# Setup loads in another order, and the first norm's weights turned by the PE

### What does this kernel compute?

```python
def _rmsnorm(x, g):
    y = xf * lax.rsqrt(jnp.mean(xf * xf, axis=-1, keepdims=True) + RMS_EPS)
    return y * g

# pooling mixer: group g has window POOL_WINDOWS[g]
mean = (cs[hi] - cs[lo]) / cnt
outs.append(mean - u)                       # u = _rmsnorm(h, norm_mix)
y = einsum('btgc,gcd->btgd', p, pool_w) * pool_scale
h = h + y
```

### What does the change do?

The table of pool bands is loaded in three parts, one for each kind, each with its own semaphore. The vector `norm_mix` is loaded as eight rows of 128, turned to columns by one PE transposition into bank 7 and copied to SBUF by VectorE, in place of a load that wrote four bytes per descriptor. The identity and these rows come right behind the first band, then tile 1, the second band, `pool_scale`, and the pool weights in two halves. VectorE makes the band of tile 1 before it scales the weights, and scales half of the weights on either side of the low part of tile 0. In the unrolled steps ScalarE squares the tile two ahead before it rounds the pooled tile.

```diff
--- before.py
+++ after.py
@@ -206,6 +206,7 @@
         pw_hi = sb("pw_hi", [P, KD, GD], f32r, phase1)
         pw_lo = sb("pw_lo", [P, KD, GD], f32r, phase1)
         nmix = sb("nmix", [P, KD], f32, phase1)
+        nmix_rows = sb("nmix_rows", [KD, P], f32, phase1)
         pscale = sb("pscale", [P, D], f32, phase1)
         nffn = sb("nffn", [P, D], f32, phase1)
         rw = sb("rw", [P, KD, NE], f32, phase1)
@@ -313,8 +314,12 @@
             return bank[:, b:b + 2, :].rearrange("p a b -> p (a b)")
 
 
-        loaded_pool = sem("loaded_pool")
-        loaded_pw = sem("loaded_pw")
+        loaded_kind0 = sem("loaded_kind0")
+        loaded_kind1 = sem("loaded_kind1")
+        loaded_nmix = sem("loaded_nmix")
+        nmix_turned = sem("nmix_turned")
+        nmix_out = sem("nmix_out")
+        loaded_pw = [sem(f"loaded_pw{i}") for i in range(2)]
         loaded_c = sem("loaded_c")
         loaded_h = [sem(f"loaded_h{s}") for s in range(4)]
         stored_h = [sem(f"stored_h{s}") for s in range(2)]
@@ -448,16 +453,25 @@
 
             sp.dma_start(h_in[0:META, 0, :], meta_tokens).then_inc(loaded_h[0], 16)
             sp.dma_start(h_in[META:P, 0, :], x2[0:P - META, :]).then_inc(loaded_h[0], 16)
-            sp.dma_start(cst[:, 0:POOL_COLS], consts[:, 0:POOL_COLS]).then_inc(loaded_pool, 16)
-            sp.dma_start(pw[:], pool_w[0].rearrange("g (k p) d -> p (g k) d", p=P)).then_inc(loaded_pw, 16)
-            sp.dma_start(pscale[:], pool_scale[0].partition_broadcast(P)).then_inc(loaded_pw, 16)
-            with nc.allow_non_contiguous_dma(reason="a column of 128 channels per chunk"):
-                sp.dma_start(nmix[:], norm_mix[0].rearrange("(k p) -> p k", p=P)).then_inc(loaded_pw, 16)
+            def load_kind(kind, done):
+
+                at = slice(kind * G * P, (kind + 1) * G * P)
+                sp.dma_start(cst[:, at], consts[:, at]).then_inc(done, 16)
+
+            load_kind(0, loaded_kind0)
+            sp.dma_start(ident[:], consts[:, cols["ident"][0]:cols["ident"][1]]).then_inc(loaded_nmix, 16)
+            sp.dma_start(nmix_rows[:], norm_mix[0].rearrange("(k p) -> k p", p=P)).then_inc(loaded_nmix, 16)
             load_tile(1, 1)
+            load_kind(1, loaded_kind1)
+            sp.dma_start(pscale[:], pool_scale[0].partition_broadcast(P)).then_inc(loaded_pw[0], 16)
+            pool_w_v = pool_w[0].rearrange("g (k p) d -> p (g k) d", p=P)
+            for i in range(2):
+                half = slice(KD // 2 * i, KD // 2 * (i + 1))
+                sp.dma_start(pw[:, half], pool_w_v[:, half]).then_inc(loaded_pw[i], 16)
             load_tile(2, 2)
             sp.dma_start(nffn[:], norm_ffn[0].partition_broadcast(P)).then_inc(loaded_c, 16)
             sp.dma_start(rw[:], router_w[0].rearrange("(k p) e -> p k e", p=P)).then_inc(loaded_c, 16)
-            sp.dma_start(ident[:], consts[:, cols["ident"][0]:cols["ident"][1]]).then_inc(loaded_c, 16)
+            load_kind(2, loaded_c)
             load_tile(3, 3)
             with nc.allow_non_contiguous_dma(reason="a column"):
                 sp.dma_start(chunk[:], consts[:, cols["chunk"][0]:cols["chunk"][1]]).then_inc(loaded_c, 16)
@@ -710,13 +724,16 @@
                 def here(a):
                     return i0 + a in range(NT) or not isinstance(j, int)
 
+                early = isinstance(j, int) and i0 < FIRST
+                if here(2) and early:
+                    square_in(i0, j, 2)
                 if here(1):
                     act.wait_ge(pooled, upto(i0, j, 1))
                     if upto(i0, 0, -1) > 0:
                         act.wait_ge(projected, upto(i0, j, -1))
                     nc.scalar.activation(pooled_hi[:, (i0 + 1) % 2, :], two_banks(0), ACT.Copy)\
                       .then_inc(pooled_hi_done, 1)
-                if here(2):
+                if here(2) and not early:
                     square_in(i0, j, 2)
                 if here(-1):
                     s = (i0 - 1) % 4
@@ -917,11 +934,11 @@
                 nc.vector.tensor_scalar(band[:, s % 2, :], const("pool")[:, kind * G * P:(kind + 1) * G * P],
                                         inv1[:, s:s + 1], None, ALU.mult).then_inc(banded, 1)
 
-            def step(i0, j):
+            def step(i0, j, banded_before=False):
                 def here(a):
                     return i0 + a in range(NT) or not isinstance(j, int)
 
-                if here(2):
+                if here(2) and not banded_before:
                     make_band(i0, j, 2)
                 if here(-3):
                     s = (i0 - 3) % 2
@@ -954,15 +971,26 @@
                     nc.vector.tensor_tensor(h_mid[:, s, :], two_banks(2), h_in[:, i0 % 4, :],
                                             ALU.add).then_inc(mixed, 1)
 
-            dve.wait_ge(loaded_pool, 16)
+            dve.wait_ge(loaded_kind0, 16)
             make_band(-1, 0, 1)
-            dve.wait_ge(loaded_pw, 48)
-            for k in range(KD):
-                g = k // 2
-                nc.vector.scalar_tensor_tensor(out=pw[:, k, :], in0=pw[:, k, :], scalar=nmix[:, k:k + 1],
-                                               in1=pscale[:, g * GD:(g + 1) * GD], op0=ALU.mult,
-                                               op1=ALU.mult).then_inc(weights_scaled, 1)
-            step(-1, 0)
+            dve.wait_ge(nmix_turned, 1)
+            nc.vector.tensor_copy(nmix[:], bank[:, 7, 0:KD]).then_inc(nmix_out, 1)
+            dve.wait_ge(nmix_out, 1)
+            dve.wait_ge(loaded_kind1, 16)
+            make_band(0, 0, 1)
+
+            def scale_weights(i):
+
+                dve.wait_ge(loaded_pw[i], 32 - 16 * i)
+                for k in range(4 * i, 4 * i + 4):
+                    g = k // 2
+                    nc.vector.scalar_tensor_tensor(out=pw[:, k, :], in0=pw[:, k, :], scalar=nmix[:, k:k + 1],
+                                                   in1=pscale[:, g * GD:(g + 1) * GD], op0=ALU.mult,
+                                                   op1=ALU.mult).then_inc(weights_scaled, 1)
+
+            scale_weights(0)
+            step(-1, 0, banded_before=True)
+            scale_weights(1)
             for k in range(0, KD, 4):
                 dve.wait_ge(weights_hi, k // 4 + 1)
                 nc.vector.tensor_tensor(pw_lo[:, k:k + 4], pw[:, k:k + 4], pw_hi[:, k:k + 4].bitcast(f32),
@@ -1313,9 +1341,13 @@
                 if here(-2) and not tail:
                     turn_rows(i0, j)
 
+            pe.wait_ge(loaded_nmix, 32)
+            turn_block(bank[:, 7, 0:KD], nmix_rows[:]).then_inc(nmix_turned, 1)
             for i in range(-1, FIRST):
                 if i == 2:
                     pe.wait_ge(loaded_c, 16 * SMALL)
+                if i == FIRST - 1:
+                    pe.wait_ge(nmix_out, 1)
                 step(i, 0)
             with pe.Fori(0, TURNS) as j:
                 for r in range(BODY):
```

### Where does the old version spend its time?

One profiled execution on the slowest core, in us unless ns is written; L12 is line 12 of the kernel. 1 busy time (PEld: TensorE's weight loads), 2 busy tenths in 40 slices (PEclk: granted clock), 3 DMA queues, 4 the chain that ended last, 5 costly groups with the idle time before them and its releaser, 6 DMA issues.

```text
span 2507.2 us, 54474 instructions
## 1 busy us (share of the span) xinstructions
PE 2414.9 (96%) x20348; PEld 2397.2 (96%) x20348; DVE 1321.7 (53%) x1770; ACT 1212.1 (48%) x1798; POOL 686.7 (27%) x860
## 2 busy tenths in 40 slices
PE   7946999999999999999999999999999999999997
PEld 6946999999999999999999999999999999999997
DVE  5665545555454545545554545555454545545474
ACT  5753444444444444444444444444444444444464
POOL 0012324050423315051322315051322305042101
PEclk9977999999999999999999999999999999999998
DMA  7743566566666666666666657666666657666794
GB/s 221 218 143 95 181 199 196 191 188 207 181 203 185 184 190 195 201 184 202 184 193 191 189 186 196 200 190 209 176 193 197 184 191 201 199 185 203 225 325 171
DMA packets 437005, 486.03 MB, mean 194 GB/s; under 512 B 22241, under 2 KB 417233, under 8 KB 436978
## 3 DMA queue, kind: packets, MB, share of 16 engines
q1 hardware_dynamic: 411250, 433.82, 55.4%
q0 software_dynamic: 21120, 35.08, 6.1%
q10 hardware_dynamic: 4608, 16.78, 1.7%
HBM read 443.26 MB, written 42.50 MB: 194 GB/s over the span
## 4 chain that ended last, share of the span: by engine, by line
PE 95%; DVE 2%; DMA 1%; ACT 1%; issue 1%; POOL 0%; SPq 0%; DVEq 0%; ACTq 0%; POOLq 0%
PE bank L1248 92%; PE bank L1253 3%; DMA h_acc<-h_mid 0%; DVE marks_v L1027 0%; DMA nmix<-in_norm_mix 0%; DVE picks L1111 0%; DMA x_left<-u_rows,idx_chunk 0%; DVE pooled_lo L935 0%; DVE h_mid L954 0%; DVE pw L962 0%; ACT squares L704 0%; ACT w_hi L752 0%; DVE u_out L945 0%; DVE lg L1006 0%; DVE key_t L1051 0%
## 5 line engine op out<-in xcount | busy, mean ns | idle before, releaser
L1145 DVE TENSOR_TENSOR w_lo<-raw,w_hi 128x1024 fp32r<-128x1024 f32 x765 | 936.4, 1224 | 551.0 <-ACT w_hi L795 540.5
L1248 PE MATMUL bank<-x_hi,w_hi 128*128 128x258 f32 x4096 | 1160.3, 283 | 5.2 <-issue 3.3
L1248 PE MATMUL bank<-x_lo,w_hi 128*128 128x258 f32 x4096 | 1163.0, 284 | 0.0
L1248 PE MATMUL bank<-x_hi,w_lo 128*128 128x258 f32 x4096 | 1145.5, 280 | 0.0
L795 ACT ACTIVATE w_hi<-raw 128x1024 fp32r<-128x1024 f32 x765 | 804.9, 1052 | 239.7 <-PE bank L1248 208.9
L1248 PEld LDWEIGHTS bank<-x_hi,w_hi 128*128 128x128 f32 x4096 | 777.4, 190 | 9.7 <-issue 9.7
L1248 PEld LDWEIGHTS bank<-x_hi,w_lo 128*128 128x128 f32 x4096 | 781.9, 191 | 0.0
L1248 PEld LDWEIGHTS bank<-x_lo,w_hi 128*128 128x128 f32 x4096 | 776.7, 190 | 0.0
L1248 PE MATMUL bank<-hid_hi,w_hi 128*128 128x258 f32 x2048 | 584.1, 285 | 0.0
L1248 PE MATMUL bank<-hid_lo,w_hi 128*128 128x258 f32 x2048 | 581.0, 284 | 0.0
L1248 PE MATMUL bank<-hid_hi,w_lo 128*128 128x258 f32 x2048 | 574.0, 280 | 0.0
(11 more groups left out here) (173 smaller groups left out, 1149.8 us busy)
## 6 DMA issues: line engine op xcount, KB each, us to landing
raw<-in_moe_w_gate SPq DMA_DIRECT2D x128, 1024.0 KB, 5.3
raw<-in_moe_w_up SPq DMA_DIRECT2D x128, 1024.0 KB, 5.9
raw<-in_moe_w_down SPq DMA_DIRECT2D x128, 1024.0 KB, 4.8
h_in<-in_x SPq DMA_DIRECT2D x18, 512.0 KB, 5.6
x_rows<-h_acc ACTq DMA_DIRECT2D x16, 512.0 KB, 5.7
out<-x_rows ACTq DMA_DIRECT2D x16, 512.0 KB, 4.2
h_acc<-h_mid SPq DMA_DIRECT2D x17, 448.0 KB, 4.8
u_rows<-u_out SPq DMA_DIRECT2D x17, 448.0 KB, 3.0
```

The source lines that it names most:

```text
L1145: nc.vector.tensor_tensor(w_lo[:, a % 4], quarter_view(a // 2 % 4, a % 2), w_hi[:, a % 4].bitcast(f32), ALU.subtract).then_inc(split_lo, 1)
L1248: return nc.tensor.matmul(dst, lhs, rhs, start=start, stop=stop)
```

### How long did it take before?

| | value |
|---|---|
| median of three runs | 2509.0 us (2508.81 to 2510.64) |
| the profiled execution, its own time | 2509.01 us |
| its span in the trace | 2507.2 us |
| PE busy | 2414.9 us (96%) |
| DVE, ACT busy | 1321.7, 1212.1 us (53%, 48%) |
| first square (tile 0 has landed) | starts 4.70 us |
| first pooling of tile 0 on the PE | starts 7.26 us, 3.78 us long |
| rounding of pooled tile 0 on ACT | starts 11.08 us, 1.02 us long |
| pooling of tile 1, tile 2, tile 3 | start 16.90, 25.08, 31.59 us |
| first projection | starts 20.31 us |
| last load of the head (nfin) has landed | 21.16 us |
| DMA in a slice from 3.4 us to 4.5 us | 399 GB/s |

### What happened to the run time?

The kernel needs nearly the same time, 0.21% less.

The changed kernel takes 2504.59 us (median of 20 runs, 2502.99 to 2506.8), the kernel before 2510.34 us (20 runs, 2507.74 to 2512.09). The ratio is 0.9979 with a 95% interval of 0.9973 to 0.9985: 5.75 us less by the medians, 3.8 to 6.8 us by the interval. The two profiled executions differ a little otherwise: 2509.01 and 2504.7 us by their own times, 2507.2 and 2501.8 us by their spans, so 5.4 us in what the traces show.

A forecast was written before the change was run, and what follows sets the result against it. The PE, nearly always busy from 34.12 us on, was taken to set the pace, so the head's 34.12 - 28.0 = 6.1 us would all be kept, giving 2503.0 us, range 2500.5 to 2506.5.

The forecast's parts named there:

- 6.1 us saved in the head: Up to the projection of tile 2: it begins near 28.0 us instead of 34.12.
- the late norm_mix as the first wait to go: Load at the head: norm_mix lands at about 5.6 us instead of 11.75, where the PE had idled 5.86 us.
- The step that failed: Head loads: pool_scale and half the weights land at about 10.7 us; first projection near 17.6 instead of 20.31, gaining 2.7 us.
- That the gain is kept: After the head: all 6.1 us reach the end, since the PE sets the pace from the projection of tile 2.
- The way to the other side: Head: rounding waits for tile 4's late load and half clock lasts longer; if outweighing the gain, 2510.5 us; slower: 0.03.

### Why was the prediction right in sum and wrong in its terms?

The prediction was 2503.0 us, in a range of 2500.5 to 2506.5, from one sum: 6.1 us saved in the head and all of it kept. The time came out at 2504.59 us, a gain of 5.75 us, so the range held it. By the traces it is made otherwise: 4.2 us from the head in one trace of the changed kernel and 3.8 in another, and 1.5 us from a stretch that the prediction did not speak of. That the total came so close is in part luck. Without those 1.5 us the kernel would have taken about 2506.1 us (an estimate, 2504.59 + 1.49), near the upper end of the range. The forecast also started from 2509.0 us, the median of three runs, where 20 runs gave 2510.34.

**The main cause.** ScalarE now squares each of the first tiles before it rounds the tile in front of it. So the band of the next tile is ready when the rounding ends, and VectorE goes straight to the low part that the PE waits for. With the squares of tiles 2, 3 and 4 (steps 0 to 2) put back behind the rounding, and all else changed, the kernel took 2507.7 us instead of 2504.59, and the projection of tile 2, from which on the PE is nearly always busy, started at 32.64 us instead of 30.19 (34.12 in the kernel before). That is 2.45 of the 3.9 us gained up to there; against a second trace of the changed kernel it is 3.2 of 4.7 us. With the square of tile 1 put back too it took 2510.16 us, 0.9998 of the kernel before (0.9988 to 1.0008), and that projection started at 34.40 us: nothing was left. So the other 1.5 us of the head's gain need tile 1's square and band to be done before the weights land. Scaling the weights in two halves, with the low part of tile 0 between them, lets tile 1 be pooled from 15.30 us instead of 16.90; it was not tried without the rest of the order, so its own share is not shown.

**The loads make it possible, and gain nothing alone.** With the new loads and the old order on the engines the kernel took 2511.46 us (1.0004 of before, 0.9994 to 1.0013). With the old loads and the new order it took 2508.76 us (0.9993, 0.9983 to 1.0003): it gains less, since tile 1 then lands at 13.16 us and its band delays the scaling. The prediction named the late norm_mix as the first wait to go. It went (the vector had landed by 5.95 us instead of 11.75), but the wait for the pool weights took its place, until 12.32 us, and it is the order of the work around it that saved something. With the norm's weights loaded early but as a column of four-byte pieces, 2.9 of the 4.1 us gained up to the projection of tile 4 were still there, and the kernel took 2506.23 us.

**The step that failed: when the weights land.** The prediction took 350 to 400 GB/s for the loads and had pool_scale and half of the pool weights in place at 10.7 us; they were at 12.32. Between 2 and 10 us the windows show 279 GB/s after the change and 342 before:

```profile
2.00:10.00 8.00, 3.04 (x14) 2.95 (x15) 0.92 (x5) 2.91 (x7) 0.00 (x0) 1.00 0.96 279
```

```profile
2.00:10.00 8.00, 2.74 (x13) 2.74 (x14) 0.65 (x2) 1.47 (x4) 0.00 (x0) 1.00 0.98 342
```

The DMA engines' time was taken up alike (0.96 and 0.98), and moved less. The other traces repeat it: 282 to 299 GB/s in four with the new loads, 263 in one with the norm's weights as a column, 338 in one with the old loads. Which load is the slow one was not tried. A second part of the lateness is that the loads do not land one after the other: up to and with the first half of the pool weights they hold 2.69 MB, and by 12.32 us 3.15 MB had been moved (256 GB/s in 0 to 12.32 us), so some of what follows had gone ahead. The late weights put the first projection at 19.13 us and not at 17.6. The half clock did the rest: the first projection took 3.9 us where the prediction had 3.3, so that tile 2 was pooled at 23.02 us and not at 20.9, and projected at 30.19 and not at 28.0. The gain up to there is 3.9 us where 6.1 had been forecast. In the second trace of the changed kernel, with the clock full there, the three starts are 19.38, 22.30 and 29.46 us, and the gain is 4.7.

**That the gain is kept** was right in the main. 3.9 us at the projection of tile 2 are 4.1 us at that of tile 4 (47.45 to 43.37) and 4.16 us at the experts (218.34 to 214.18), with the PE busy 99% of the loop. In the second trace 4.7 us are 4.6 at tile 4 and 3.8 at the experts; there the clock fell to half at 145 us, with the last tiles still in work, instead of at 151.

**The way to the other side** had two parts: ScalarE, which now squares tile 4 before it rounds tile 3, would wait for a late load, and the half clock would last longer. The load of tile 4 did come late for the new order. The timeline after shows it (start, length, engine, line, operation, and the wait before it):

```profile
30.08 1.06 ACT L718 ACTIVATE squares<-h_in 128x1024 f32<-128x1024 f32 x1 [2.69 <-DMA h_in<-in_x]
```

ScalarE waits 2.69 us for that load, and the rounding of tile 3, whose pooling ended near 29.6 us (27.64 + 1.95), starts only at 31.46. It cost the PE nothing there, because it was projecting tile 2 and turning tile 0 until 34 us. The half clock did not last longer; it ended at about 21 us in one trace of the changed kernel and before the first projection in the other, and at about 22 us in the kernel before.

**What the prediction did not have** is the 1.5 us at the start of the experts. In both traces of the changed kernel the first 960 products ran at full clock throughout and took 114.97 us. In the traces of the kernel before and of five variants they began at or fell to half clock for about 3 us (6 us in one), and took 116.33 to 117.67 us. The changed kernel is the one that starts them earliest, at 214.2 and 214.6 us against 216.4 to 219.2, and the work ahead of them is the same. Whether it is the moment or something else that decides is open: in eight traces it goes with the kernel, of which only the changed one was traced twice, and none shows why. Nor is it certain that it is there in most executions; the interval of the measured gain, 3.8 to 6.8 us, holds the head's 4.1 us alone as well.

### What carries over to other kernels?

When a load at the head is the first wait, look at the load right behind it and at what each engine does while it waits: here one wait was replaced by another that ended at the same time, and the gain came from doing the independent work (squares, bands) in the gap and ahead of the step that the PE waits for. In a software pipeline that is still filling, put the work for the next tile before the work that depends on the PE. An order of loads and an order of engines that fit each other should be tried together, since neither alone measured as a clear gain here.

### What did the runs show of the hardware?

- The granted clock in the records is no guide before its first change. In the kernel before, the first 16 products of 128x128 took 3.78 us in a stretch that reads 1.00, and 16 of the same form took 3.75 us later where it reads 0.50 and 2.02 us at a true 1.00. The first ones ran at 1.2 GHz whatever the column says.
- The clock's state in the head differs between two executions of the same program: half until about 21 us in one, full through the first projection in the other, which moved the projection of tile 2 by 0.7 us. The Trainium skill says so too: "TensorE: Matmul & The Clock Gate", section "What's actually happening", calls the number of slow products at the start variable from run to run. The two traces agree. The state at the end of the mixer differs too: the clock fell to half at about 151 us in the one and at 145 us in the other, where 16 products of the router then took 1.08 us instead of 0.64.
- Loads in smaller portions, in the order of use, moved 279 GB/s between 2 and 10 us where the old sequence moved 342, at nearly the same busy share of the DMA engines (0.96 and 0.98). Four more traces with these loads show 282 to 299 GB/s, one more with the old ones 338.
